# The two parts of h interleaved element by element, in an attention layer of 32-bit products

### What is the reference?

```python
mod = cs @ w_ada[layer] + b_ada[layer]
sh1, sc1, g1, sh2, sc2, g2 = jnp.split(mod, 6, axis=-1)
h = rms_norm(x, norm1_g[layer]) * (1 + sc1[:, None]) + sh1[:, None]
proj = h @ w_in[layer]          # NA q, k, v and DA q, k, v
...
na_o = rms_norm(neighbourhood_attention(na_q, na_k, na_v, na_rpb[layer]), na_out_g[layer])
da_o = differential_attention(da_q, da_k, da_v, t5_table, lam)
da_o = (rms_norm(da_o, da_subln_g[layer]) * (1.0 - lam_init)).reshape(B, S, DA_WIDTH)
mix = jnp.concatenate([na_o, da_o], axis=-1) @ w_out[layer]
x = x + g1[:, None] * mix
h2 = rms_norm(x, norm2_g[layer]) * (1 + sc2[:, None]) + sh2[:, None]
ff = (jax.nn.silu(h2 @ w_gate[layer]) * (h2 @ w_up[layer])) @ w_down[layer]
x = x + g2[:, None] * ff
return rms_norm(x, final_g)
```

### What does the change do?

High and low part of h alternate element by element in each block of Hs, so that the two parts of any 64 consecutive tokens are 128 consecutive columns. The queries and the last 64 band tokens use these as stationary operand directly, and the two GpSimd copies go. All other uses of a part read or write every second element. The projected rows then come in pairs (high, low) per token: the queries are folded by another 0/1 matrix, fold_pairs, and the probabilities of the last 64 band tokens are made twice, pair by pair, by a second Exp in each NA step, which replaces one of two turning products there. The late tiles move to the second half of each block (tokens 256 to 511).

```diff
--- before.py
+++ after.py
@@ -145,6 +145,7 @@
         ones, fold, ident = sb("ones", P), sb("fold", T), sb("ident", P)
+        fold_pairs = sb("fold_pairs", T)
...
@@ -164,7 +165,6 @@
-        h_own = at(store_at, "h_own", 4096, KT * P, F32R)
...
@@ -176,15 +176,15 @@
         late = at(h_at, "late", 0, 2 * KT * S)
-        late_halves = late[:, :].rearrange("p (b s) -> p b s", s=S)[:, :, S // 2:S]
-        rest_halves = at(h_at, "rest", 0, 2 * KT * S, F32R)[:, :].rearrange("p (b s) -> p b s", s=S)[:, :, S // 2:S]
-        NB_NA, XO = 2 * HEADS, 2 * HEADS + PAIRS
-        E_AT = XO + KT // 4
-        PT_AT = E_AT + 6
-        diag = at(h_at, "diag", 5632, 2 * P)
-        sq_da, sq_na = at(h_at, "sq_da", 4096, 512), at(h_at, "sq_na", 4608, 512)
-        rstd_o = at(h_at, "rstd_o", 5120, 512)
-        root_o, rstd_na = at(h_at, "root_o", 6144, T), at(h_at, "rstd_na", 6208, T)
+        late_k = late[:, :].rearrange("p (k s) -> p k s", s=2 * S)[:, :, S:2 * S]
+        K_NA = HEADS
+        K_XO = K_NA + PAIRS // 2
+        K_E = K_XO + KT // 8
+        K_PT = K_E + 3
+        diag = at(h_at, "diag", 7168, 2 * P)
+        sq_da, sq_na = at(h_at, "sq_da", 4096, 512), at(h_at, "sq_na", 5120, 512)
+        rstd_o = at(h_at, "rstd_o", 6144, 512)
+        root_o, rstd_na = at(h_at, "root_o", 7424, T), at(h_at, "rstd_na", 7488, T)
...
@@ -242,11 +241,11 @@
         def hk(k, part):
-            return Hs[:, (2 * k + part) * S:(2 * k + part + 1) * S]
+            return Hs[:, 2 * k * S:2 * (k + 1) * S].rearrange("p (s w) -> p w s", w=2)[:, part]
 
         def own_h(k):
 
-            return h_own[:, k * P:(k + 1) * P]
+            return Hs[:, 2 * k * S:2 * k * S + P]
 
@@ -275,28 +274,27 @@
         def da_bias(h):
 
-            return late_halves[:, 2 * h:2 * h + 2]
+            return late_k[:, h]
 
         def na_bias(i):
-            return late_halves[:, NB_NA + i, 0:BAND]
+            return late_k[:, K_NA + i // 2, (i % 2) * (S // 2):(i % 2) * (S // 2) + BAND]
 
         def xo(k):
-            return late_halves[:, XO + k // 4, (k % 4) * T:(k % 4 + 1) * T]
+            return late_k[:, K_XO + k // 8, (k % 8) * T:(k % 8 + 1) * T]
 
         def exps(a, tile=None):
 
-            b = E_AT + 2 * (a % 3)
+            e = late_k[:, K_E + a % 3]
             if tile is not None:
-                first = tile % 2 * P
-                return late_halves[:, b + tile // 2, first:first + (P if a < HEADS or tile == 0 else REST)]
-            return late_halves[:, b:b + 2] if a < HEADS else late_halves[:, b, 0:BAND]
+                return e[:, tile * P:(tile + 1) * P] if a < HEADS or tile == 0 else e[:, 2 * P:3 * P]
+            return e if a < HEADS else e[:, 0:BAND]
 
         def rest_h(k):
 
-            return rest_halves[:, E_AT + k // 2, (k % 2) * P:(k % 2 + 1) * P]
+            return Hs[:, 2 * (k * S + P):2 * (k * S + P) + P]
 
         def probs_t(a):
-            return late_halves[:, PT_AT + a % 2]
+            return late_k[:, K_PT, (a % 2) * (S // 2):(a % 2 + 1) * (S // 2)]
@@ -369,10 +367,10 @@
-            def turn(src, b, first=0):
+            def turn(src, b, first=0, by=fold):
 
                 for i in range(4):
-                    last = pe.matmul(bank(b, T, first + i * T), src[:, i * P:(i + 1) * P], fold[:, :], start=True, stop=True)
+                    last = pe.matmul(bank(b, T, first + i * T), src[:, i * P:(i + 1) * P], by[:, :], start=True, stop=True)
...
@@ -403,10 +401,9 @@
-                turn(y_q[:, (g % 2) * NCOL:(g % 2 + 1) * NCOL], QT_BANK[g]).then_inc(q_folded, 1)
-
-            pe.wait_ge(sel_made, 3)
-            pe.wait_ge(own_made, 2)
+                turn(y_q[:, (g % 2) * NCOL:(g % 2 + 1) * NCOL], QT_BANK[g], by=fold_pairs).then_inc(q_folded, 1)
+
+            pe.wait_ge(sel_made, 5)
...
@@ -470,7 +467,6 @@
             for g in range(2):
-                pe.wait_ge(rest_made, 2)
                 pe.wait_ge(kna_kept, 4)
@@ -501,8 +497,7 @@
                 else:
                     pe.matmul(bank(2 + a % 2, P), exps(a, 0), d, start=True, stop=True)
-                    for i in range(2):
-                        last = pe.matmul(bank(2 + a % 2, P, P)[i * REST:(i + 1) * REST], exps(a, 1), d, start=True, stop=True)
+                    last = pe.matmul(bank(2 + a % 2, P, P), exps(a, 1), d, start=True, stop=True)
@@ -753,6 +748,11 @@
             def exp(a):
                 act.wait_ge(shifted, a + 1)
+                if a >= HEADS:
+                    act.activation(exps(a, 1).rearrange("p (s w) -> p s w", w=2),
+                                   exps(a)[:, P:BAND].unsqueeze(2).broadcast_to([P, REST, 2]),
+                                   ACT.Exp, bias=nmax[:, a:a + 1], scale=-1.0).then_inc(rest_exped, 1)
+                    act.wait_ge(rest_exped, a - HEADS + 1)
                 act.activation(exps(a), exps(a), ACT.Exp, bias=nmax[:, a:a + 1], scale=-1.0, accum_out=rs[:, a:a + 1]).then_inc(exped, 1)
@@ -973,10 +973,7 @@
                 if a < HEADS:
-                    def rows(ap):
-                        return ap.rearrange("p (b s) -> p b s", s=S // 2)
-
-                    dve.tensor_tensor_reduce(exps(a), rows(bank(a % 2)), da_bias(a), 1.0, 3e38, ALU.add, ALU.min, m)\
+                    dve.tensor_tensor_reduce(exps(a), bank(a % 2), da_bias(a), 1.0, 3e38, ALU.add, ALU.min, m)\
                         .then_inc(shifted, 1)
@@ -1196,8 +1193,9 @@
...
@@ -1205,26 +1203,22 @@
-
-            pool.wait_ge(h_lo, KT)
-            for w in range(2):
-                src = Hs[:, :].rearrange("p (k w s) -> p k w s", w=2, s=S)[:, :, w, 0:T]
-                pool.tensor_copy(both(h_own[:, :])[:, :, w], src.bitcast(F32)).then_inc(own_made, 1)
+            for i in range(2):
+                pool.affine_select(out=fold_pairs[:, :], in_=fold_pairs[:, :], compare_op=ALU.not_equal, fill=1.0, base=-i,
+                                   pattern=[[-2, T]], channel_multiplier=1).then_inc(sel_made, 1)
+                pool.wait_ge(sel_made, i + 4)
 
             pool.wait_ge(w_used, H_KNA)
-            pool.dma_start(late_halves[:, 0:NB_NA], bias_da.rearrange("p (b s) -> p b s", s=S // 2)).then_inc(bias_da_in, 16)
-            pool.dma_start(late_halves[:, NB_NA:XO, 0:BAND], bias_na.rearrange("p (b s) -> p b s", s=BAND)).then_inc(bias_na_in, 16)
-            pool.dma_start(late_halves[:, XO:XO + KT // 4], x_own.rearrange("p (b s) -> p b s", s=S // 2)).then_inc(xo_in, 16)
-
-            for w in range(2):
-                src = Hs[:, :].rearrange("p (b k w s) -> p b k w s", k=2, w=2, s=S)[:, :, :, w, P:BAND]
-                dst = rest_halves[:, E_AT:E_AT + KT // 2].rearrange("p b (k w t) -> p b k w t", k=2, w=2)[:, :, :, w]
-                pool.tensor_copy(dst, src.bitcast(F32)).then_inc(rest_made, 1)
+            pool.dma_start(late_k[:, 0:HEADS], bias_da.rearrange("p (h s) -> p h s", s=S)).then_inc(bias_da_in, 16)
+            for i in range(2):
+                pool.dma_start(late_k[:, K_NA + i].rearrange("p (b s) -> p b s", s=S // 2)[:, :, 0:BAND],
+                               bias_na[:, 2 * i * BAND:2 * (i + 1) * BAND].rearrange("p (b s) -> p b s", s=BAND)).then_inc(bias_na_in, 16)
+            pool.dma_start(late_k[:, K_XO:K_E], x_own.rearrange("p (k s) -> p k s", s=S)).then_inc(xo_in, 16)
 
...
```

More of the change, by code:

```diff
@@ L216, in layer @@
         s1_made, t1_made, h_hi, h_lo = sem("s1_made"), sem("t1_made"), sem("h_hi"), sem("h_lo")
-        own_made, rest_made = sem("own_made"), sem("rest_made")
         k_kept, k_kept_v, yq_kept, q_folded, q_kept = sem("k_kept"), sem("k_kept_v"), sem("yq_kept"), sem("q_folded"), sem("q_kept")
         v_kept, kna_kept, vna_kept = sem("v_kept"), sem("kna_kept"), sem("vna_kept")
-        bias_ready = sem("bias_ready")
+        bias_ready, rest_exped = sem("bias_ready"), sem("rest_exped")
         scored, shifted, exped, rinv_made, diag_made = \
@@ L1198, in _ @@
             pool.memset(fold[:, :], 0.0).then_inc(const_made, 1)
+            pool.memset(fold_pairs[:, :], 0.0).then_inc(const_made, 1)
             pool.memset(ident[:, :], 0.0).then_inc(const_made, 1)
-            pool.wait_ge(const_made, 6)
+            pool.wait_ge(const_made, 7)
             pool.affine_select(out=ident[:, :], in_=ident[:, :], compare_op=ALU.not_equal, fill=1.0, base=0,
@@ L1226, in _ @@
                 pool.tensor_scalar(da_bias(h), da_bias(h), -1.0, None, ALU.mult).then_inc(bias_ready, 1)
-            pool.wait_ge(bias_na_in, 16)
+            pool.wait_ge(bias_na_in, 32)
             for i in range(PAIRS):
```

### What did one profiled run look like?

The page is one execution under the profiler, slowest core; times in us unless marked ns, Lnnn a source line. Parts: engine busy times, 40 slices in busy tenths (PEclk is TensorE's granted clock), DMA queues, the critical chain, the costliest instruction groups (busy, mean ns, idle before and its releaser), DMA issues.

```text
span 965.7 us, 8782 instructions; the slowest of 8 cores (957.1 to 965.7 us)
## 1 busy us (share of the span) xinstructions
PE 788.7 (82%) x3234; PEld 574.1 (59%) x3234; DVE 765.1 (79%) x847; ACT 469.6 (49%) x537; POOL 40.6 (4%) x35
## 2 busy tenths in 40 slices
PE   7487777889688999997999678888888788778877
PEld 2365565567566799865775555555555555445545
DVE  0898898878677587775869999888788888877886
ACT  4221122771111132322259468677677666666664
POOL 0000001000000028000001200000000000000000
PEclk9799989899897887886769879999999999999998
DMA  8999999999999999999968999999999999999994
GB/s 246 343 325 315 328 318 330 339 340 336 333 344 316 346 337 339 335 345 339 327 218 280 339 345 346 330 343 346 342 334 345 344 335 336 347 343 333 340 346 162
DMA packets 44460, 314.70 MB, mean 326 GB/s; under 512 B 4897, under 2 KB 5169, under 8 KB 6785
## 3 DMA queue, kind: packets, MB, share of 16 engines
q1 hardware_dynamic: 43634, 311.14, 95.3%
q0 software_dynamic: 784, 3.01, 1.0%
HBM read 313.61 MB, written 0.52 MB: 325 GB/s over the span
## 4 chain that ended last, share of the span: by engine, by line
DMA 45%; PE 33%; DVE 14%; ACT 5%; issue 2%; SPq 1%; POOL 1%; DVEq 0%; ACTq 0%
DMA raw<-in_w_gu 14%; DMA raw<-in_w_in 13%; DMA raw<-in_w_down 12%; DVE w_lo L881 8%; DMA raw<-in_w_ada 5%; PE PS L367 5%; PE PS L368 4%; ACT w_hi L663 3%; DVE raw L888 3%; PE PS L434 2%; PE PS L436 2%; PE PS L435 2%; PE PS L387 2%; PE PS L396 1%; PE PS L397 1%
## 5 line engine op out<-in xcount | busy, mean ns | idle before, releaser
L663 ACT ACTIVATE w_hi<-raw 128x1024 fp32r<-128x1024 f32 x391 | 395.8, 1051 | 380.5 <-DMA raw<-in_w_in 262.5
L881 DVE TENSOR_TENSOR w_lo<-raw,w_hi 128x1024 fp32r<-128x1024 f32 x391 | 465.1, 1227 | 117.2 <-ACT w_hi L663 115.5
L888 DVE CUSTOM_DVE_ANT_0 raw<-raw,cs 128x2048 f32<-128x2048 f32 x96 | 219.9, 2303 | 23.6 <-DMA raw<-in_w_ada 23.3
L367 PE MATMUL PS<-w_hi,h 128*128 128x512 f32 x352 | 157.5, 447 | 53.4 <-DVE w_lo L881 52.8
L368 PE MATMUL PS<-w_lo,h 128*128 128x512 f32 x352 | 141.8, 403 | 0.0
L367 PEld LDWEIGHTS PS<-w_hi,h 128*128 128x128 f32 x352 | 67.9, 193 | 118.1 <-DVE w_lo L881 78.5
L367 PE MATMUL PS<-w_hi,f_parts 128*128 128x512 f32 x176 | 79.2, 450 | 26.5 <-DVE w_lo L881 26.4
L396 PE MATMUL PS<-Hs,w_hi 128*128 128x512 f32 x128 | 55.5, 433 | 35.5 <-DVE w_lo L881 35.5
L368 PEld LDWEIGHTS PS<-w_lo,h 128*128 128x128 f32 x352 | 68.2, 194 | 9.0
L368 PE MATMUL PS<-w_lo,f_parts 128*128 128x512 f32 x176 | 72.0, 409 | 0.0
L434 PE MATMUL PS<-w_hi,Hs 128*128 128x512 f32 x128 | 55.5, 433 | 18.7 <-DVE w_lo L881 18.7
(11 more groups left out here) (167 smaller groups left out, 922.5 us busy)
## 6 DMA issues: line engine op xcount, KB each, us to landing
raw<-in_w_ada SPq DMA_DIRECT2D x96, 1024.0 KB, 17.1
raw<-in_w_gu SPq DMA_DIRECT2D x88, 1024.0 KB, 19.2
raw<-in_w_in SPq DMA_DIRECT2D x48, 1024.0 KB, 16.4
raw<-in_w_down SPq DMA_DIRECT2D x42, 1024.0 KB, 19.7
raw<-in_w_out SPq DMA_DIRECT2D x16, 1024.0 KB, 7.0
xh<-in_x SPq DMA_DIRECT2D x4, 1024.0 KB, 10.5
late<-in_bias_da POOLq DMA_DIRECT2D x1, 2048.0 KB, 24.2
raw<-in_w_down SPq DMA_DIRECT2D x3, 512.0 KB, 17.1
```

The lines of the kernel that those rows point to most:

```text
L367: pe.matmul(bank(b), stationary(k), hi, start=k == 0, stop=False)
L663: act.activation(w_hi[:, hi_half(n)], raw[:, raw_half(n)], ACT.Copy).then_inc(hi_made, 1)
L881: dve.tensor_tensor(w_lo[:, raw_half(n)], raw[:, raw_half(n)], w_hi[:, hi_half(n)].bitcast(F32), ALU.subtract)\
L888: dve.tensor_tensor_reduce(raw[:, a:a + UNIT], raw[:, a:a + UNIT], cs[:, :], 1.0, 0.0, ALU.mult, ALU.add, modp[:, b:b + 1]).then_inc(ada_d ...
```

### How long did it take before?

| what | before |
|---|---|
| time, median of three (lowest to highest) | 966.21 us (963.61 to 968.67) |
| the profiled execution: its time, its span | 967.5 us, 965.7 us |
| busy share of the span: PE, PE weight load, DVE, ACT, POOL | 82%, 59%, 79%, 49%, 4% |
| mean rate of all transfers | 326 GB/s |
| chain that ended last: DMA, PE, DVE, ACT | 45%, 33%, 14%, 5% |

### What happened to the run time?

The edit cost 5.6% of the run time.

| what | before | after |
|---|---|---|
| time, median (lowest to highest) | 967.44 us (963.61 to 969.62) | 1019.85 us (1015.03 to 1022.12) |
| after divided by before, 95% interval | | 1.056 (1.0532 to 1.0588); the quotient of the two medians is 1.054 |
| the profiled execution: its time, its span | 967.5 us, 965.7 us | 1022.1 us, 1020.3 us |
| mean rate of all transfers | 326 GB/s | 308 GB/s |

(The time before holds one run more than the table ahead of the prediction.) The change makes the kernel 52 us slower. The page of the kernel after shows where: the span in 40 slices of 25.5 us, and the chain that ended last.

A forecast was written before the change was run, and what follows sets the result against it. The prediction took the weight stream to bound the kernel where the change acts. Copies 0 us, second Exp +0.4 us and turning products -1.6 us summed to -1.2 us, so about 965 us, range 960 to 974.

The forecast's parts named there:

- The read of every second element: TensorE reading parts of h in steps of two elements: named as a risk, no term in the sum.
- strongest way to slower: DA keys: moving columns in steps of two come at half pace, +26 us, 992 us; chance of slower overall 0.23.
- a rule on accesses per line: SBUF reads: two hits per 16-byte line keep full bandwidth, which a step of two fp32 elements just has.
- the slack of the DA keys' stage: DA keys: TensorE busy 100.43 of 135 us, so a small loss would be hidden.
- The price of the alternative: DA keys at half pace: 384 matmuls at 0.42 us are 161 us against 135 us, +26 us, so 992 us.
- The GpSimd copies are worth 0 us: Removed GpSimd copies: the first matmul reading the own columns' copy waited last for ScalarE's copy of the keys; 0 us.
- -1.2 us in the softmax steps: Four NA steps: +0.4 us for the second Exp, -1.6 us for turning products, in sum -1.2 us.
- the second Exp of the last step: Last NA step: TensorE idles until the Exp, so some 0.4 us are added; elsewhere assumed hidden behind matmuls.
- the turning product that goes: Each of four NA steps loses one half-width turning product, about 0.4 us by estimate, 1.6 us off in all.
- The weight stream sets the pace: Where the change acts, weight transfers bound the time: 98% filled at 326 GB/s in the DA keys, 88% in attention steps.

### Why was the prediction wrong?

**The cause.** TensorE takes moving columns that lie two elements of 32 bits apart at half pace: 0.45 us per matmul of 512 columns instead of 0.23 us, at a granted clock of 1.00. Put alone into the kernel before, for the DA keys only, this read brought the kernel from 962.58 to 1010.73 us; taken out of the changed kernel in both keys' projections, with all else of the change kept, it brought the time to 963.85 us, 1.0012 of before (0.9993 to 1.0031). The DA keys' read is 48 of the 52 us by which the changed kernel is slower, the NA keys' read 4.3 us. What inside TensorE or its memory sets that pace, no run shows.

**The read of every second element, put at nothing: the step that failed.** The prediction named exactly this read as its strongest way to slower, but its sum has no term for it, and it forecast 965 us with a chance of 0.23 on slower. Its grounds were a rule on accesses per line and the slack of the DA keys' stage (100.43 us busy of 135), which would hide a small loss. The slack is real, but of its 34.6 us 11.4 lie ahead of the first matmul, and the measured cost is 173.01 - 100.43 = 72.6 us of TensorE time. What exceeds the other 23.2 us, 49.4 us, is nearly all of the 50 us that the stage grew by (135 to 185 us). The first matmul of the stage, whose stretch starts at 30 us, in the kernel before and in the changed one:

```profile
41.38 0.77 PE L396 MATMUL PS<-Hs,w_hi 128*128 128x512 f32 x1 [12.32 <-DVE w_lo L881]
```

```profile
41.98 0.78 PE L394 MATMUL PS<-Hs,w_hi 128*128 128x512 f32 x1 [12.32 <-DVE w_lo L881]
```

**A rule taken over without a row.** None of the rows that the prediction rests on showed TensorE reading with a step. The Trainium skill, SBUF — State Buffer, in the section on the DMA port swizzle, says that two accesses to a 16-byte line keep full bandwidth. A step of two elements of 4 bytes makes just two, and ran at half pace (0.45 us); a step of four makes one, and ran at 0.46 us; runs of two make two, and ran at 0.45 us. For TensorE's moving operand the measurement decides: the pace did not follow the accesses per line.

**The price of the alternative: right mechanism, mis-sized.** For the case that the read goes at half pace the prediction gave +26 us and 992 us, from 384 matmuls at the 0.42 us seen where the clock was low, 161 us. Half pace is what came, but 384 at 0.45 us are 173 us, and the 135 us it compared with include the time ahead of the first matmul, which remains (12 us in the changed kernel): 185 us, 50 us more than before. The second place where h moves, the NA keys, was left out altogether. Its stage grew from 54.60 to 66.80 us; with consecutive reads in the DA keys alone the changed kernel took 968.18 us, with consecutive reads in the NA keys as well 963.85 us, so this is worth 4.3 us.

**"The GpSimd copies are worth 0 us": consistent.** The queries' first matmul had waited for ScalarE's copy of the keys, not for GpSimd. With the copies gone and the moving reads consecutive the time could not be told from that of the kernel before.

**"-1.2 us in the softmax steps": not seen.** The prediction took 0.4 us on for the second Exp of the last step and 0.4 us off per step for the turning product that goes. In the last step the Exp put the turning products off by 0.22 us (2.12 instead of 1.90 us behind the start of the ScalarE instruction ahead), and from the first turning product to the product behind them it took 0.98 us (541.15 to 542.13) instead of 1.32 us (491.68 to 493.00), 0.34 us less. So in the last step the saving is near the 0.4 us assumed, and the Exp costs about half of its 0.4 us. But the changed kernel with consecutive moving reads took 1.3 us more than the kernel before, with an interval from -0.7 to +3.0 us that leaves -1.2 us out. Where the gain is lost, no run shows.

**The weight stream sets the pace: true only while the engines keep up.** In the DA keys the transfers fell from 326 to 241 GB/s. Little of what was lost there was made up: behind it the weights already moved at 322 to 347 GB/s in all but two of the slices from the tenth to the last but one. Of the 12 us by which the NA keys' stage grew, 7 came back in the stage behind it.

### What carries over to other kernels?

Interleaving two parts so that one reader finds them side by side makes another reader step over the other part. Look at which operand moves through TensorE and which is loaded ahead and stays (the stationary one): as the stationary operand a step of two cost nothing that can be seen here, as the moving operand it halved the matmul rate. Where two parts must stand side by side, try to alternate them in long runs: in the DA keys runs of 64 columns moved at full pace, runs of two at half. Runs of 64 would still put the two parts of 64 tokens side by side; the whole kernel was not run with that layout. And a stage's slack must be held against the whole cost of a doubled operation, not against a small loss.

### What did the runs show of the hardware?

- With moving columns in steps or in runs of two, the pace followed neither the distance (0.45 us at a step of two, 0.46 us at four) nor the number of gaps (0.45 us in runs of two, with half the gaps of a step of two). Runs of 64 columns lost nothing (0.23 us). 512 columns in 0.45 us and 192 in 0.174 us (66.80 us over 384) are both about 1.1 columns per ns.
- That pace did not follow the granted clock: 384 matmuls of 192 columns took 66.80 us at 0.81 and 66.80 us at 1.00. In the kernel before with the step of two alone, the first matmuls of the DA keys started 0.45 us apart at a granted clock of 0.50 (the lower level, 1.2 GHz) as well as later at 1.00 (2.4 GHz). In the unchanged kernel, with consecutive columns, they started 0.42 to 0.43 us apart at 0.50 and 0.23 us at 1.00. So the step cost 0.03 us per matmul at the lower level and 0.22 us at the higher. First the stretch of 42 to 46 us and two matmuls of it with the step of two, then of the kernel before:

```profile
42.00:46.00 4.00, 3.08 (x7) 2.25 (x8) 4.00 (x4) 0.00 (x0) 0.00 (x0) 0.50 1.00 350
44.43 0.64 PE L399 MATMUL PS<-Hs,w_hi 128*128 128x512 f32 x1
44.88 0.64 PE L400 MATMUL PS<-Hs,w_hi 128*128 128x512 f32 x1
```

```profile
42.00:46.00 4.00, 4.00 (x11) 3.14 (x10) 3.96 (x7) 0.00 (x0) 0.00 (x0) 0.50 0.99 328
44.51 0.63 PE L397 MATMUL PS<-Hs,w_hi 128*128 128x512 f32 x1
44.93 0.63 PE L398 MATMUL PS<-Hs,w_lo 128*128 128x512 f32 x1
```

- A stationary operand in steps of two loads nearly as fast. The DA values' weight loads in the changed kernel with consecutive moving reads, then in the kernel before (shortest, median, longest ns; the longest fall where the clock was low):

```profile
L434 PEld LDWEIGHTS PS<-w_hi,Hs x128: 192/193/334, 216.3 to 333.7; 128*128 128x128 f32 x128
```

```profile
L434 PEld LDWEIGHTS PS<-w_hi,Hs x128: 186/188/334, 217.9 to 336.6; 128*128 128x128 f32 x128
```

The load takes 193 ns instead of 188, within the 0.23 us of the matmul beside it.
